# adaLN modulation in pieces inside the first feed-forward, on eight cores of Trainium2

## Chip, cores and metric

One Trainium2 chip, eight of its cores, one program on all of them. Each core takes one prompt sequence of 2048 tokens and 16 decode tokens. The metric is the device time of one execution in microseconds (us), that of the slowest core; lower is better.

## The reference, cut to what matters

One layer of a decoder trunk: feed-forward, mixer, feed-forward, each inside a norm, a modulation and a gate. The modulation is one product of the conditioning vectors (one for the prompt, 16 for the decode tokens: 17 columns) with w_ada, a matrix of 1024 x 9216:

```python
mod = (jax.nn.silu(c) @ w_ada + b_ada).reshape(c.shape[0], N_MOD, 1, D_MODEL)
sh1, sc1, g1, shm, scm, gm, sh2, sc2, g2 = [mod[:, i] for i in range(N_MOD)]
h = modulate(rms_norm(x, ln_ffn1_pre), sh1, sc1)
x = x + 0.5 * g1 * rms_norm(swiglu(h, ffn1_w_gate, ffn1_w_up, ffn1_w_down), ln_ffn1_post)
...
```

Of the nine vectors the first feed-forward needs shift and scale (sh1, sc1) at its start and the gate (g1) at the end of its first half; the other six belong to the mixer and the second feed-forward.

## The kernel before

The kernel is written with a small helper class that records for each tile who wrote and read it, and places semaphore waits from that. Each engine runs its instructions in the order of the program. All matmuls go through line 181, all activations through line 192, all DMA issues through line 175, so the profile tells them apart by tiles. DMAs of x, cT and the small inputs are issued by the sync queue (SP); all weights are issued by GpSimd (Pool), which casts them from f32 to bf16 on the way. A DMA issue waits in its queue until its target buffer is free, and what stands behind it in the queue waits too.

*Opening (lines 297 to 337).* SP issues the constants, the decode tokens, the four 2 MB blocks of x (tile xT_sb) and last cT. ACT computes silu of cT. w_ada is loaded in nine column blocks of 1024, each by eight DMAs of [128, 1024] (256 KB as bf16), into two buffers; PE does 8 x 8 matmuls of 128x128 weights by 17 columns for each block, into three PSUM banks. DVE then adds the bias for all 72 column groups (modT) and makes the six coefficient tiles (Acoef, Gcoef). A barrier over all engines ends the stage.

*Feed-forward (ffn, lines 342 to 478), called twice.* It works in two halves of two blocks of 512 tokens. prenorm_s and prenorm (lines 370 to 393) compute the norm with matmuls by a matrix of constants (ones_d) and apply Acoef and shift. The gate/up loop (lines 401 to 428) runs over 11 pairs of j (jg): one DMA of w_gate and one of w_up, 512 KB each, into one of two buffers each (wg, wu); then for each j and each token block (bi) eight matmuls of gate and eight of up (128x512), silu on ACT and the product on DVE; in the first half also 16 matmuls with 16 decode columns for each j. One j and one block, 16 matmuls, is called a group below; a pair has four groups, and decode columns behind the second and fourth. The down loop (lines 430 to 450) runs over eight column groups of w_down with 22 matmuls for each block. PSUM banks 0 to 3 carry gate and up, 4 the norm sums and the decode columns, 5 to 7 are used in the down loop and the norm behind it.

*Mixer (line 481 on).* It loads w_in in tiles [128, 8, 128] through a ring of six buffers (w_ring) and w_out in tiles of the same shape through a ring of two (wo). Its decode part runs first, with matmuls of 16 columns.

Of the kernel before, what the change touches and what calls it, by code (L numbers as in the profile page):

```python
# [240 lines left out]
def _build(nc, es, stage):  # L241
# [35 lines left out]
    def SB(name, shape, dt=F32, stack=es):  # L277
        return stack.enter_context(nc.sbuf_tensor(name, shape, dt))
# [27 lines left out]
    kb.op(dve, lambda e: e.memset(eps_col[:], EPS), W=[eps_col])  # L306
    kb.op(dve, lambda e: e.memset(one_col[:], 1.0), W=[one_col])

    with contextlib.ExitStack() as ms:
        cT = SB("cT_sb", [128, 8, 17], F32, ms)  # L310
        siluT = SB("siluT", [128, 8, 17], BF16, ms)
        wada = [SB(f"wada{i}", [128, 8, 1024], BF16, ms) for i in range(2)]
        kb.dma(sp, "in", cT[:], cT_d.rearrange("(c p) t -> p c t", p=128), W=[cT])
        kb.A(siluT[:], cT[:], AF.Silu)
        wada_v = wada_d.rearrange("(c p) n -> p c n", p=128)
        for i in range(9):
            wb = wada[i % 2]
            for kcx in range(8):
                kb.dma(pool, "w", wb[:, kcx, :], wada_v[:, kcx, i * 1024:(i + 1) * 1024], W=[Sl(wb, kcx)])
            for fc in range(8):  # L320
                g = i * 8 + fc
                bank, off = g // 24, (g % 24) * 17
                for kcx in range(8):
                    kb.mm(Sl(pb[bank][:, off:off + 17], g), Sl(wb[:, kcx, fc * 128:(fc + 1) * 128], kcx),
                          siluT[:, kcx, :], start=(kcx == 0), stop=(kcx == 7))
        for bank in range(3):
            kb.tt(modT[:, bank * 24:(bank + 1) * 24, :],
                  Sl(pb[bank][:, 0:408].rearrange("p (g t) -> p g t", t=17)),
                  cst[:, C_BADA + bank * 24:C_BADA + (bank + 1) * 24, None].broadcast_to([128, 24, 17]),
                  ALU.add)  # L330
        for l in range(3):
            lnpre = cst[:, C_LN + 16 * l:C_LN + 16 * l + 8, None].broadcast_to([128, 8, 17])
            lnpost = cst[:, C_LN + 16 * l + 8:C_LN + 16 * l + 16, None].broadcast_to([128, 8, 17])
            kb.stt(Acoef[l][:], modT[:, (3 * l + 1) * 8:(3 * l + 2) * 8, :], 1.0, lnpre, ALU.add, ALU.mult)
            kb.stt(Gcoef[l][:], modT[:, (3 * l + 2) * 8:(3 * l + 3) * 8, :], 0.5 if l != 1 else 1.0, lnpost,
                   ALU.mult, ALU.mult)
        barrier(kb)

    def shift(l):
        return modT[:, (3 * l) * 8:(3 * l + 1) * 8, :]  # L340
# [1 line left out]
    def ffn(l, fi, last):  # L342
        A, G, sh = Acoef[l], Gcoef[l], shift(l)
        with contextlib.ExitStack() as fs:
# [13 lines left out]
            rs = SB(f"rs{fi}", [128, NS], F32, fs)  # L358
            sgs = SB(f"sgs{fi}", [128, NS], F32, fs)

            hT = [Sl(hy[:, b * 2048:(b + 1) * 2048].bitcast(BF16).rearrange("p (c t) -> p c t", t=512), b)
                  for b in range(2)]
            yv = [Sl(hy[:, 4096:8192].rearrange("p (c t) -> p c t", t=512), 2),
# [31 lines left out]
            for half in range(2):  # L395
                blks = [2 * half, 2 * half + 1]
                if half == 0:
                    prenorm_s()
                for bi, blk in enumerate(blks):
                    prenorm(blk, bi)  # L400
                for jg in range(NJ // 2):
                    wgb, wub = wg[jg % 2], wu[jg % 2]
                    kb.dma(pool, "w", wgb[:], wg_v[:, :, jg * 256:(jg + 1) * 256], W=[wgb])
                    kb.dma(pool, "w", wub[:], wu_v[:, :, jg * 256:(jg + 1) * 256], W=[wub])
                    for jj in range(2):
                        j = 2 * jg + jj
                        js = slice(jj * 128, (jj + 1) * 128)
                        for bi in range(2):
                            n = cnt["n"]
                            cnt["n"] += 1  # L410
                            pg, pu = pb[n % 2], pb[2 + n % 2]
                            for kcx in range(8):
                                kb.mm(pg[:], wgb[:, kcx, js], Sl(hT[bi].ap[:, kcx, :], bi), kcx == 0, kcx == 7)
                            for kcx in range(8):
                                kb.mm(pu[:], wub[:, kcx, js], Sl(hT[bi].ap[:, kcx, :], bi), kcx == 0, kcx == 7)
                            s = sg[n % 2]
                            kb.A(s[:], pg[:], AF.Silu)
                            kb.tt(Sl(actT[bi][:, j, :], j), s[:], pu[:], ALU.mult)
                        if half == 0:
                            o = 64 + 32 * (j % 2)  # L420
                            psg = Sl(pb[4][:, o:o + NS], ("sg", j % 2))
                            psu = Sl(pb[4][:, o + NS:o + 2 * NS], ("su", j % 2))
                            for kcx in range(8):
                                kb.mm(psg, wgb[:, kcx, js], hsT[:, kcx, :], kcx == 0, kcx == 7)
                            for kcx in range(8):
                                kb.mm(psu, wub[:, kcx, js], hsT[:, kcx, :], kcx == 0, kcx == 7)
                            kb.A(sgs[:], psg, AF.Silu)
                            kb.tt(Sl(actsT[:, j, :], j), sgs[:], psu, ALU.mult)
                pend = []
                for dc in range(8):  # L430
                    wdb = wd[dc % 2]
                    kb.dma(pool, "w", wdb[:], wd_v[:, :, dc * 128:(dc + 1) * 128], W=[wdb])
                    for bi in range(2):
                        m = cnt["m"]
                        cnt["m"] += 1
                        py = pb[5 + m % 2]
                        for j in range(NJ):
                            kb.mm(py[:], wdb[:, j, :], Sl(actT[bi][:, j, :], j), j == 0, j == NJ - 1)
                        while pend:
                            pend.pop(0)()  # L440
                        kb.A(Sl(yv[bi].ap[:, dc, :], *yv[bi].slots), py[:], AF.Copy)
                        s = sq[cnt["q"] % 4]
                        cnt["q"] += 1
                        kb.A(s[:], py[:], AF.Square)
                        pend.append(lambda s=s, bi=bi, dc=dc: kb.mm(pb[4][:, :] if bi == 0 else pb[7][:, :], ones_d[:],
                                                                   s[:], start=(dc == 0), stop=(dc == 7), inc=True))
                    if half == 0:
                        psy = Sl(pb[3][:, dc * NS:(dc + 1) * NS], ("ys", dc))
                        for j in range(NJ):
                            kb.mm(psy, wdb[:, j, :], Sl(actsT[:, j, :], j), j == 0, j == NJ - 1)  # L450
                while pend:
                    pend.pop(0)()
                for bi, blk in enumerate(blks):
                    cols = slice(blk * 512, (blk + 1) * 512)
                    stp = pb[4][:, :] if bi == 0 else pb[7][:, :]
                    r = rstd[cnt["r"] % 2]
                    cnt["r"] += 1
                    kb.rsqrt(r[:], stp, eps_col[:])
                    for dc in range(8):
                        t = tmp[cnt["t"] % 2]  # L460
                        cnt["t"] += 1
                        kb.stt(t[:], Sl(yv[bi].ap[:, dc, :], *yv[bi].slots), G[:, dc, 0:1], r[:], ALU.mult, ALU.mult)
                        kb.tt(Sl(xT[:, dc, cols], blk), Sl(xT[:, dc, cols], blk), t[:], ALU.add)
                    if last:
                        kb.dma(sp, "out", yT_dv[:, :, cols], Sl(xT[:, :, cols], blk), R=[Sl(xT, blk)])
                if half == 0:
                    ysv = pb[3][:, 0:8 * NS].rearrange("p (c t) -> p c t", t=NS)
                    kb.cp(sm[0][:], Sl(ysv, *[("ys", dc) for dc in range(8)]))
                    kb.tt(sqs[:], sm[0][:], sm[0][:], ALU.mult)
                    for c in range(8):  # L470
                        kb.mm(pb[2][:, 0:NS], ones_d[:], sqs[:, c, :], start=(c == 0), stop=(c == 7), inc=True)
                    kb.rsqrt(rs[:], pb[2][:, 0:NS], eps_col[:])
                    kb.tt(sm[1][:], sm[0][:], rs[:, None, :].broadcast_to([128, 8, NS]), ALU.mult)
                    kb.tt(sm[2][:], sm[1][:], G[:, :, 1:17], ALU.mult)
                    kb.tt(xsT[:], xsT[:], sm[2][:], ALU.add)
                    if last:
                        kb.dma(sp, "out", ysT_d.rearrange("(c p) t -> p c t", p=128), xsT[:], R=[xsT])
# [563 lines left out]
```

How the kernel before makes its waits and increments, by code:

```python
    def _wait(self, eng, need):  # L125
        for src, cnt in need.items():
            if eng.seen.get(src, 0) >= cnt:
                continue
            eng.h.wait_ge(src.sem, cnt * (16 if isinstance(src, _Chan) else 1))
            eng.seen[src] = cnt
# [15 lines left out]
    def op(self, eng, fn, R=(), W=(), inc=True):  # L146
        if self.dry:
            return
        R = self._keys(R)
        W = self._keys(W)
        self._wait(eng, self._deps(eng, R, W))
        ins = fn(eng.h)
        if inc:
            ins.then_inc(eng.sem, 1)
            eng.count += 1
            tok = (eng, eng.count)
        else:
            tok = (eng, eng.count + 1)
        self._register(tok, R, W)
# [64 lines left out]
    def finish(self):  # L224
        for ch in self.chans.values():
            if self.sp.seen.get(ch, 0) < ch.count:
                self.sp.h.wait_ge(ch.sem, ch.count * 16)
        for e in (self.pe, self.act, self.dve, self.pool):
            if e.count:
                self.sp.h.wait_ge(e.sem, e.count)
# [702 lines left out]
def barrier(kb):  # L933
    engs = [kb.pe, kb.act, kb.dve, kb.pool, kb.sp]
    for e in engs:
        for o in engs:
            if o is not e and o.count and e.seen.get(o, 0) < o.count:
                e.h.wait_ge(o.sem, o.count)
                e.seen[o] = o.count
        for ch in kb.chans.values():
            if ch.count and e.seen.get(ch, 0) < ch.count:
                e.h.wait_ge(ch.sem, ch.count * 16)
                e.seen[ch] = ch.count
    kb.res.clear()
```

## Time and profile before

| what | value |
|---|---|
| median of 2 runs | 2288.73 us (2284.08 to 2293.39) |
| profiled execution, own time | 2292.29 us |
| its span (first to last instruction, slowest core) | 2290.9 us |
| spans of the eight cores | 2266.8 to 2290.9 us |
| mean granted TensorE clock of the cores | 0.822 to 0.832 |
| PE matmuls busy | 1452.0 us, 63% |
| DVE, ACT, Pool busy | 734.4, 661.6, 300.5 us |
| read from HBM | 274.13 MB |

How to read it: the clock is a share of full speed; at 1.0 TensorE runs at 2.4 GHz, at 0.5 at 1.2 GHz. In the rows, PE is a matmul, SPq an issue in the sync queue. "x8" is a count, the first number the start or the stretch in us from the span's start, and what stands in square brackets is how long the engine was idle just before, and what ended it. DMA sizes are those written (bf16 where the load casts); what is read as f32 is twice that.

### The profile page before, as it was taken

What the parts mean: (1) busy time and instruction counts of PE and PEld (TensorE: products, weight loads), DVE (VectorE), ACT (ScalarE), POOL (GpSimd) and SP (SyncE); (2) the same over time, 40 slices, a digit from 0 to 9 for tenths busy, and PEclk for the clock granted to TensorE, in tenths of its full rate; (3) what the DMA queues carried; (4) which work ended last, traced back from release to release, by engine and by line L of the source; (5) the groups of instructions that cost most, each with busy time, mean ns of one, the idle gap of its engine ahead of it and who ended that gap; (6) DMA issues with size and microseconds to landing.
All of it is one profiled execution on the core that took longest, in us unless ns stands there. A gap on an engine that the chain in (4) does not pass through costs nothing.

```text
span 2290.9 us, 24273 instructions; the slowest of 8 cores (2266.8 to 2290.9 us)
## 1 busy us (share of the span) xinstructions
PE 1452.0 (63%) x8289; PEld 674.6 (29%) x8289; DVE 734.4 (32%) x1201; ACT 661.6 (29%) x1066; POOL 300.5 (13%) x358
## 2 busy tenths in 40 slices
PE   0126999839999012464555456546448999479993
PEld 0112444314444011131122123113214444234441
DVE  0003220051210414466377276266532220432103
ACT  0005111241112002454354345345342112241121
POOL 1220110101110220210111111111010111001110
PEclk9998999959999555676777777677669999789997
DMA  9894666705565795843356356344144566625763
GB/s 205 138 149 56 74 69 61 84 0 74 74 69 51 99 104 96 79 43 32 33 51 60 32 56 60 33 46 47 15 54 52 71 70 64 124 37 74 81 63 86
DMA packets 390151, 158.46 MB, mean 69 GB/s; under 512 B 264976, under 2 KB 372496, under 8 KB 390032
## 3 DMA queue, kind: packets, MB, share of 16 engines
q0 software_dynamic: 359200, 130.31, 51.6%
q1 hardware_dynamic: 30832, 26.61, 4.2%
q8 instruction: 69, 1.13, 0.2%
q14 instruction: 50, 0.41, 0.1%
HBM read 274.13 MB, written 13.05 MB: 125 GB/s over the span
## 4 chain that ended last, share of the span: by engine, by line
PE 56%; DVE 12%; DMA 11%; ACT 9%; issue 8%; SPq 2%; POOL 0%; DVEq 0%; ACTq 0%; POOLq 0%
PE pb L181 55%; DMA wada<-w_ada 4%; DMA w_ring<-w_in 4%; DVE tmp L209 3%; DVE xT_sb L197 3%; SPq L175 2%; DMA wo<-w_out 2%; DVE mtmp L209 1%; DMA wd<-w_down 1%; ACT hy L192 1%; PE pb L185 1%; ACT L192 1%; ACT T L192 1%; DVE Zs L213 1%; ACT Sbf L192 1%
## 5 line engine op out<-in xcount | busy, mean ns | idle before, releaser
L181 PE MATMUL pb<-hy,wg 128*128 128x512 bf16 x1408 | 340.3, 385 | 23.4 <-ACT hy L192 23.4
L181 PE MATMUL pb<-hy,wu 128*128 128x512 bf16 x1408 | 334.4, 380 | 0.0
L181 PE MATMUL pb<-actT,wd 128*128 128x512 bf16 x1408 | 315.3, 380 | 3.7 <-DMA wd<-w_down 3.6
L197 DVE TENSOR_TENSOR actT<-sg,pb 128x512 bf16<-128x512 f32 x176 | 121.1, 688 | 491.7 <-PE pb L181 479.9
L181 PE MATMUL pb<-mhT,w_ring 128*128 128x512 bf16 x768 | 190.5, 410 | 63.3 <-ACT mhT L192 56.6
L192 ACT ACTIVATE sg<-pb 128x512 f32<-128x512 f32 x176 | 105.1, 597 | 434.3 <-PE pb L181 434.3
L181 PEld LDWEIGHTS pb<-hy,wg 128*128 128x128 bf16 x1408 | 135.7, 99 | 185.0 <-issue 33.9
L181 PEld LDWEIGHTS pb<-hy,wu 128*128 128x128 bf16 x1408 | 138.4, 98 | 168.7 <-issue 4.6
L181 PEld LDWEIGHTS pb<-actT,wd 128*128 128x128 bf16 x1408 | 137.0, 98 | 167.6 <-issue 6.1
L175 POOL DMA_DIRECT2D w_ring<-w_in x120 | 106.1, 886 | 453.3 <-PE pb L181 384.1
L209 DVE SCALAR_TENSOR_TENSOR tmp<-hy,Gcoef,rstd 128x512 f32<-128x512 f32 x64 | 47.7, 745 | 343.2 <-ACT rstd L192 343.2
L192 ACT ACT_TABLE_LOAD x50 | 64.2, 1283 | 223.8 <-DMA cT_sb<-cT 68.6
L181 PEld LDWEIGHTS pb<-mhT,w_ring 128*128 128x128 bf16 x768 | 78.4, 104 | 168.6 <-issue 94.2
L175 POOL DMA_DIRECT2D wg<-w_gate x44 | 38.6, 877 | 676.0 <-PE pb L181 637.7
L181 PE MATMUL pb<-siluT,wada 128*128 128x17 bf16 x576 | 24.6, 175 | 144.1 <-DMA wada<-w_ada 73.7
L192 ACT ACTIVATE hy<-pb 128x512 f32<-128x512 f32 x64 | 38.2, 597 | 266.3 <-PE pb L181 266.3
L181 PE MATMUL pb<-mixT,wo 128*128 128x512 bf16 x256 | 84.3, 488 | 22.0 <-DVE mixT L197 18.9
L181 PE MATMUL pb<-sq,ones_d 128*128 128x512 bf16 x128 | 56.9, 472 | 51.3 <-ACT sq L192 51.0
L175 POOL DMA_DIRECT2D wd<-w_down x32 | 43.0, 1348 | 316.6 <-PE pb L181 307.4
L181 PE MATMUL pb<-qT,Sbf 128*128 128x64 bf16 x128 | 30.0, 234 | 84.8 <-ACT Sbf L192 84.8
L175 POOL DMA_DIRECT2D wo<-w_out x40 | 35.0, 878 | 356.6 <-PE pb L181 348.1
L192 ACT ACTIVATE T<-pb 128x512 f32<-128x512 f32 x64 | 37.7, 596 | 149.0 <-PE pb L181 148.9
(198 smaller groups left out, 1497.3 us busy)
## 6 DMA issues: line engine op xcount, KB each, us to landing
w_ring<-w_in POOLq DMA_DIRECT2D x120, 256.0 KB, 7.4
wg<-w_gate POOLq DMA_DIRECT2D x44, 512.0 KB, 8.1
wu<-w_up POOLq DMA_DIRECT2D x44, 512.0 KB, 9.6
wd<-w_down POOLq DMA_DIRECT2D x32, 704.0 KB, 8.6
wada<-w_ada POOLq DMA_DIRECT2D x72, 256.0 KB, 12.2
wo<-w_out POOLq DMA_DIRECT2D x40, 256.0 KB, 4.7
xT_sb<-xT SPq DMA_DIRECT2D x4, 2048.0 KB, 43.3
yT<-xT_sb SPq DMA_DIRECT2D x4, 2048.0 KB, 7.0
```

Of the source, the lines that this page charges most:

```text
L175: qeng.h.dma_start(out=_ap(out), in_=_ap(in_)).then_inc(ch.sem, 16)
L181: self.op(self.pe, lambda e: e.matmul(_ap(out), _ap(lhsT), _ap(rhs), start=start, stop=stop), R=[lhsT, rhs], W=[out], inc=inc)
L185: self.op(self.pe, lambda e: e.transpose(_ap(out), _ap(in_), _ap(ident)), R=[in_, ident], W=[out], inc=inc)
L192: self.op(self.act, lambda e: e.activation(out=_ap(out), in_=_ap(in_), func=func, **kw), R=[in_, bias, scale], W=[out])
L197: self.op(eng, lambda e: e.tensor_tensor(_ap(out), _ap(in0), _ap(in1), op), R=[in0, in1], W=[out])
L209: self.op(eng, lambda e: e.scalar_tensor_tensor(_ap(out), _ap(in0), _ap(sc), _ap(in1), op0, op1), R=[in0, sc, in1], W=[out])
L213: self.op(self.dve, lambda e: e.tensor_tensor_scan(_ap(out), _ap(d0), _ap(d1), _ap(init), op0, op1), R=[d0, d1, init], W=[out])
```

## The change

The opening's stage with its two buffers, its three adds and its barrier is taken out; cT is still issued behind x. The product with w_ada is cut into 72 pieces of 128 columns. mod_prefetch issues a piece's load, one DMA of [128, 8, 128], into a ring of three buffers; mod_piece issues loads up to three pieces from its own, does its eight matmuls of 17 columns into one of the PSUM banks 5 to 7, and adds the bias for its column group on DVE; behind the last piece of a scale or a gate it makes the coefficient tile. Pieces 0 to 15 run at the start of the first feed-forward, the other 56 two at a time behind each group of its gate/up loop, until they are used up in the seventh pair of j.

```diff
-    with contextlib.ExitStack() as ms:
...
-        wada = [SB(f"wada{i}", [128, 8, 1024], BF16, ms) for i in range(2)]
...
-        for i in range(9):
-            wb = wada[i % 2]
-            for kcx in range(8):
-                kb.dma(pool, "w", wb[:, kcx, :], wada_v[:, kcx, i * 1024:(i + 1) * 1024], W=[Sl(wb, kcx)])
...
-        barrier(kb)
+    mod_state = {"ring": None, "order": list(range(72)), "issued": 0, "done": 0, "nbank": 0}
+
+    def mod_prefetch(upto):
+        ring = mod_state["ring"]
+        while mod_state["issued"] < min(upto, 72):
+            n = mod_state["issued"]
+            g = mod_state["order"][n]
+            kb.dma(pool, "w", ring[n % len(ring)][:], wada_v[:, :, g * 128:(g + 1) * 128], W=[ring[n % len(ring)]])
+            mod_state["issued"] += 1
...
+    def mod_piece(banks):
+        n = mod_state["done"]
+        if n >= 72:
+            return False
+        ring = mod_state["ring"]
+        mod_prefetch(n + len(ring))
+        g = mod_state["order"][n]
+        wb = ring[n % len(ring)]
+        bank = banks[mod_state["nbank"] % len(banks)]
+        mod_state["nbank"] += 1
+        for kcx in range(8):
+            kb.mm(bank[:, 0:17], wb[:, kcx, :], siluT[:, kcx, :], start=(kcx == 0), stop=(kcx == 7))
+        kb.ts(Sl(modT[:, g, :], g), bank[:, 0:17], cst[:, C_BADA + g:C_BADA + g + 1], ALU.add)
+        mod_state["done"] += 1
...
+            if fi == 0:
+                mod_state["ring"] = [SB(f"wada{i}", [128, 8, 128], BF16, fs) for i in range(3)]
+                for _ in range(16):
+                    mod_piece([pb[5], pb[6], pb[7]])
...
                             kb.A(s[:], pg[:], AF.Silu)
                             kb.tt(Sl(actT[bi][:, j, :], j), s[:], pu[:], ALU.mult)
+                            if fi == 0:
+                                mod_piece([pb[5], pb[6], pb[7]])
+                                mod_piece([pb[5], pb[6], pb[7]])
```

Below, the pieces of a pair's four groups are called a0, b0 to a3, b3.

## Rows read from the trace of the kernel before

**Rows 1.** Chain that ended last, opening: start us, us, what.

```profile
18.71 22.06 SPq L175
40.81 12.05 SPq L175
52.91 15.63 DMA cT_sb<-cT
68.61 1.28 ACT L192
77.15 13.48 DMA wada<-w_ada
...
203.54 180.03 PE pb L181 x1175
```

**Rows 2.** Busy time by stretch (stretch, length, engines, then PEclk, DMA share, GB/s).

```profile
45.00:50.00 5.00, 0.00 (x0) 0.00 (x0) 0.00 (x0) 0.00 (x0) 0.00 (x0) 1.00 0.99 339
72.00:171.00 99.00, 22.96 (x549) 19.04 (x545) 3.10 (x9) 0.00 (x0) 29.59 (x56) 1.00 0.98 149
203.50:384.00 180.50, 180.38 (x1177) 86.87 (x1178) 34.04 (x66) 35.79 (x75) 19.77 (x21) 0.99 0.58 65
```

**Rows 3.** Timeline of PE, first prenorm and start of the gate/up loop.

```profile
172.33 0.36 PE L181 MATMUL pb<-sqs,ones_d 128*128 128x16 bf16 x8 [3.60 <-ACT sqs L192]
...
193.79 1.89 PE L181 MATMUL pb<-hy,wg 128*128 128x512 bf16 x8
...
203.54 3.57 PE L181 MATMUL pb<-hy,wg 128*128 128x512 bf16 x8 [6.13 <-ACT hy L192]
...
208.75 0.35 PE L181 MATMUL pb<-hsT,wg 128*128 128x16 bf16 x8
...
209.16 1.89 PE L181 MATMUL pb<-hy,wg 128*128 128x512 bf16 x8
...
216.47 1.89 PE L181 MATMUL pb<-hy,wg 128*128 128x512 bf16 x8
```

**Rows 4.** Timeline, w_out for the decode tokens; last row: issue to landing, us.

```profile
906.14 0.36 PE L181 MATMUL pb<-mixs,wo 128*128 128x16 bf16 x8 [3.60 <-DMA wo<-w_out]
907.10 0.88 POOL L175 DMA_DIRECT2D wo<-w_out  x1 [3.82 <-PE pb L181]
...
911.86 0.36 PE L181 MATMUL pb<-mixs,wo 128*128 128x16 bf16 x8 [3.20 <-DMA wo<-w_out]
...
wo<-w_out POOLq DMA_DIRECT2D x1, 256.0 KB, 4.6
```

**Rows 5.** Timeline of PE, w_in for the decode tokens; last row: landing, 950 us.

```profile
790.53 0.36 PE L181 MATMUL pb<-mhsT,w_ring 128*128 128x16 bf16 x8 [5.31 <-DMA w_ring<-w_in]
...
835.84 0.36 PE L181 MATMUL pb<-mhsT,w_ring 128*128 128x16 bf16 x8 [1.05 <-DMA w_ring<-w_in]
837.29 0.36 PE L181 MATMUL pb<-mhsT,w_ring 128*128 128x16 bf16 x8 [1.09 <-DMA w_ring<-w_in]
...
w_ring<-w_in POOLq DMA_DIRECT2D x1, 256.0 KB, 7.0
```

**Rows 6.** Timeline of PE, a burst of modulation matmuls.

```profile
90.77 1.67 PE L181 MATMUL pb<-siluT,wada 128*128 128x17 bf16 x57 [1.31 <-DMA wada<-w_ada]
```

**Rows 7.** DMA issues at 172.5, 173.4 and 217.0 us: KB, issue to landing.

```profile
wg<-w_gate POOLq DMA_DIRECT2D x1, 512.0 KB, 9.9
wu<-w_up POOLq DMA_DIRECT2D x1, 512.0 KB, 12.0
...
wg<-w_gate POOLq DMA_DIRECT2D x1, 512.0 KB, 8.2
```

**Rows 8.** Timeline of PE, down loop of the first half.

```profile
405.38 4.91 PE L181 MATMUL pb<-actT,wd 128*128 128x512 bf16 x22 [0.61 <-DMA wd<-w_down]
...
438.94 6.59 PE L181 MATMUL pb<-actT,wd 128*128 128x512 bf16 x22 [1.96 <-DMA wd<-w_down]
```

**Rows 9.** Timeline of PE, w_out for the prompt's first block.

```profile
1084.12 0.58 PE L181 MATMUL pb<-msq,ones_d 128*128 128x512 bf16 x1 [1.38 <-ACT msq L192]
1084.50 3.51 PE L181 MATMUL pb<-mixT,wo 128*128 128x512 bf16 x8
...
1089.34 0.38 PE L181 MATMUL pb<-msq,ones_d 128*128 128x512 bf16 x1 [1.33 <-ACT msq L192]
1089.56 1.89 PE L181 MATMUL pb<-mixT,wo 128*128 128x512 bf16 x8
```

More of the change, by code:

```diff
@@ L307, in _build @@
     kb.op(dve, lambda e: e.memset(one_col[:], 1.0), W=[one_col])
-    with contextlib.ExitStack() as ms:
-        cT = SB("cT_sb", [128, 8, 17], F32, ms)
-        siluT = SB("siluT", [128, 8, 17], BF16, ms)
-        wada = [SB(f"wada{i}", [128, 8, 1024], BF16, ms) for i in range(2)]
-        kb.dma(sp, "in", cT[:], cT_d.rearrange("(c p) t -> p c t", p=128), W=[cT])
-        kb.A(siluT[:], cT[:], AF.Silu)
-        wada_v = wada_d.rearrange("(c p) n -> p c n", p=128)
-        for i in range(9):
-            wb = wada[i % 2]
-            for kcx in range(8):
-                kb.dma(pool, "w", wb[:, kcx, :], wada_v[:, kcx, i * 1024:(i + 1) * 1024], W=[Sl(wb, kcx)])
[L320 to L333, printed above, removed]
@@ new lines, in _build @@
+    cT = SB("cT_sb", [128, 8, 17], F32)
+    siluT = SB("siluT", [128, 8, 17], BF16)
+    kb.dma(sp, "in", cT[:], cT_d.rearrange("(c p) t -> p c t", p=128), W=[cT])
+    kb.A(siluT[:], cT[:], AF.Silu)
+    wada_v = wada_d.rearrange("(c p) n -> p c n", p=128)
+    mod_state = {"ring": None, "order": list(range(72)), "issued": 0, "done": 0, "nbank": 0}
[6 more added lines that the diff above has]
+            mod_state["issued"] += 1
@@ L334, in _build, with mod_coefs @@
+    def mod_coefs(l, which):
+        lnpre = cst[:, C_LN + 16 * l:C_LN + 16 * l + 8, None].broadcast_to([128, 8, 17])
+        lnpost = cst[:, C_LN + 16 * l + 8:C_LN + 16 * l + 16, None].broadcast_to([128, 8, 17])
+        if which == "A":
             kb.stt(Acoef[l][:], modT[:, (3 * l + 1) * 8:(3 * l + 2) * 8, :], 1.0, lnpre, ALU.add, ALU.mult)
+        else:
             kb.stt(Gcoef[l][:], modT[:, (3 * l + 2) * 8:(3 * l + 3) * 8, :], 0.5 if l != 1 else 1.0, lnpost,
                    ALU.mult, ALU.mult)
-        barrier(kb)
+    def mod_piece(banks):
[12 more added lines that the diff above has]
+        mod_state["done"] += 1
+        i = g // 8
+        if g % 8 == 7:
+            if i % 3 == 1:
+                mod_coefs(i // 3, "A")
+            elif i % 3 == 2:
+                mod_coefs(i // 3, "G")
+        return True
```

## The prediction

> **What bounds the kernel now.** Read first the chain of waits in order of time: it shows what ends last in each stretch. The opening is a chain of loads [rows 1]: the sync queue is held by the four 2 MB loads of x, cT lands at 52.91 + 15.63 = 68.5 us, then one load of w_ada after another, and the first main matmuls run only from 203.54. The busy time by stretch [rows 2] says what these loads are limited by: in 45 to 50 us x alone comes in at 339 GB/s, read and written as f32; in 72 to 171 us w_ada comes in at 149 GB/s written as bf16, so 298 GB/s read, with the DMA engines at 0.98. In 203.5 to 384 us PE is busy for 180.38 of 180.50 us while the DMA engines are at 0.58. So the opening is bound by DMA, the first gate/up pipeline by PE.
>
> The profiled execution took 2292.3 us (span 2290.9), 3.6 above the median of the runs shown; the sum is made against it.
>
> **What goes: the wait at the front.** Before, the first matmul behind the modulation starts at 172.33 [rows 3]. Afterwards 16 pieces (shift and scale of the first layer) stand ahead of it, each one load of 256 KB.
> (a) cT. Pool holds three w_ada loads ahead of cT instead of 16, since the fourth waits for the first piece's matmuls. 13 loads of 524 kB read as f32 are 6.8 MB, at 339 GB/s 20 us: cT lands at 48.5. Bounds: 44 (8.4 MB of x, 1.6 MB of the three pieces and 0.75 MB of constants at 339 GB/s make 31.7, and 12 to start, to issue and to land cT itself) and 68.5 (no change).
> (b) The rounds. Table load 1.28 [rows 1] and silu: the first pieces run 1.8 after cT. With a ring of three, piece n+3 is loaded only when piece n's matmuls are done. The nearest row is the decode part of w_out, the same 256 KB tile of 128x128 weights with a ring of two: matmuls end at 906.50, Pool issues at 907.10 (0.6 later), the load lands 4.6 after issue, the slot's matmuls start again at 911.86 [rows 4]; a round of 5.7. Three in flight land a little later; with more in flight 7.0 was seen [rows 5]. I take 5.2, so a round of 0.36 + 0.6 + 5.2 + 0.1 = 6.3 (bounds 5.7 and 8.1). Piece 15 is the first of the fifth round after pieces 0 to 2: 48.5 + 1.8 + 5 x 6.3 + 0.4 = 82.2.
> The first prenorm matmul stands right behind it on PE, with nothing late: x is there, the coefficients are needed 2.9 us later, and the gate/up weights, issued behind piece 14, have the prenorm's 21 us (172.33 to 193.79 [rows 3]). Gain 172.3 - 82.2 = 90. Bounds: 98 (44, 5.7) and 61 (68.5, 8.1).
>
> **What is added to the gate/up loop.** 56 pieces, eight in each of the first seven pairs of j. On PE a piece is eight 17-column matmuls; a burst runs 57 in 1.67 us [rows 6], so 0.23 each, 13 us in all, a small term. Their DVE adds (one per piece) and Pool's longer issues (0.88 each) stand beside idle time: in the loop DVE is busy for 34 and Pool for 20 of 180 us [rows 2]; on the path either would cost one instruction, under 1 us, per wait. The cost is in the order of Pool's queue. Before, the weights of the next pair were issued as soon as their buffer was free, a whole pair (two j of 7.31, 209.16 to 216.47 [rows 3]: 14.62 us) ahead. Now eight w_ada issues stand between, and the last waits for PE: the load of piece n+2 waits for piece n-1. Call T the end of the seventh piece of a pair. Only then does Pool issue piece b0 of the next pair, then wg, then wu, then a1. All of the next pair waits on PE for wg.
> - wg is issued at T + 0.6 + 0.9 = T + 1.5. As the first of a burst of four such loads it landed 9.9 after issue, alone 8.2; the second of the burst, issued 0.88 later, 12.0 after, so 3.0 behind the first [rows 7]. Loads of the pieces' shape follow each other at 1.45 (835.84 to 837.29 [rows 5]). With one piece ahead I take 10.8: wg at T + 12.3, wu at T + 15.3.
> - TensorE's clock: after idle 6.13 the first eight matmuls took 3.57 us (1.2 GHz), then 1.89 for eight (2.4 GHz) [rows 3]; after idle 1.96 a run of 22 took 6.59 against 4.91 after idle 0.61 [rows 8]. So gate of the first group takes 3.4 to T + 15.8, up 1.8 to T + 17.6. Two pieces: 18.0.
> - Second group 3.45 (half of 7.31 less 0.41 for the decode columns): 21.5. Its second piece's load was issued only at T + 17.8 + 0.6, lands 4.6 later: a stall of 1.4, to T + 23.3. Decode columns 0.41 (208.75 to 209.16 [rows 3]): 23.7.
> - Third and fourth groups with their pieces: T + 31.3. Whether the stall of 1.4 drops the clock is open: idle of 1.38 stood before eight matmuls at 3.51, idle of 1.33 before eight at 1.89 [rows 9]. Half of 1.7 is added: T + 32.1.
> A pair then takes 32.1 in place of 14.6, +17.5, at six boundaries: 105. The first pair has its weights: 8 x 0.21 and one stall of 1.4, 3.1. At the seventh boundary the issue comes one group (3.9) earlier since w_ada is used up: its first group ends at T + 13.7 in place of T + 4.1 (last piece, decode columns, one group), 9.6. Sum 118. After it Pool is ahead again, and the down phase and all that follows is untouched.
> Bounds of a boundary: +12.3, where wg lands as alone (T + 9.7), wu does not hold, and no clock is lost, and +27, where the clock stays at 1.2 GHz through the pair (the second rival).
>
> A rule against the change: the pieces are read in runs of 128 elements, where before they had 1024. The w_in loads of that shape followed each other at 1.45 [rows 5], which is not slower than the old loads (56 in 99 us, 1.8 each [rows 2]), so I price the shorter runs at nothing. By the Trainium skill, DMA: Bandwidth & Descriptors, Specifications, writes below 512 B are short of line rate; by that alone pieces would come slower, which is the third rival; the trace does not bear it out at this rate of reading.
>
> **Sum.** 2292.3 - 90 + 118 = 2320 for such an execution; less 3.6, 2317 as a median. This is 1.2% above before, inside the 2% that a measurement of this kernel can tell.
>
> **Rivals.**
> First: the waits at the boundaries are short. The loads land as alone, a boundary costs 12.3, the sum 6 x 12.3 + 3 + 6 = 83 against a gain of 98: 2274. For it: wg 8.2 in [rows 7], DMA half idle in the loop. Against: four loads are issued together there. It decides where a pair takes under 27.5 us.
> Second, slower: the clock. If PE, which is now busy for half of each pair, stays at 1.2 GHz through it, up adds 1.7, the three later groups 3.4 each, the stall of 1.4 and the 0.8 go: +9.8 at six boundaries and 12 in the first pair, 71 in all: 2388. It begins where a clock lost at a stall does not return within one group; from about 3 us more per boundary the change is slower by over 2%. For it: eight matmuls at 3.51 behind a short idle [rows 9]. Against: 3.4 us after each restart the rows run at 2.4 GHz again [rows 3, 8]. The Trainium skill, TensorE: Matmul & The Clock Gate, HAM oscillation, says that a loop that waits for its weights between short bursts is throttled anew at every burst; the rows agree with one loss per restart, 1.7, which the sum has.
> Third, slower: loads. If short runs, or eight cores reading at once, double a piece's share of the DMA engines from 1.5 to 3.1, a round takes 2.9 more (five: 14.5) and each boundary 3.1 more: +33, 2350. For it: an idle of 5.31 before one w_in load in the same stretch, while other loads ran beside it [rows 5]. Against: the 1.45 there.
> Fourth: cT lands no earlier (what holds the sync queue is its own issue: 12.05 us for one load of x [rows 1]): the gain is 70, 2337.
>
> **Chances and range.** Forecast (2295 to 2335) 0.47; first 0.20; second 0.12; third 0.13; fourth 0.03; something that hides the boundaries outright, faster by over 2%, 0.05. Range 2278 to 2356: it leaves out the second, the lower end of the first and the outright gain. Faster by over 2%: 0.05; slower by over 2% (above 2334.5): 0.28; between: 0.67.
>
> **What would show it.** Right: cT lands near 48, the first main matmul starts near 104; seven times PE idles 10 to 13 us for w_gate in the first half's gate/up, with Pool issuing wg right after a wait on PE; that stretch takes about 300 us in place of 180; from the down phase on all is as before, shifted by some 28 us. Wrong: wg issued well ahead of its use, landings of wg far from 10.8, a granted clock near 0.5 through the loop, or w_ada pieces as the main releaser of PE.

## The result, and the profile after

The changed kernel takes 2318.11 us (median of 11 runs) against 2288.29 us before (10 runs, repeated with it). In some executions, whatever the kernel, the cores of one or both dies run slower, and the ratios below leave those out. Here the ratio is 1.0118, with a 95% interval of 1.0093 to 1.0143: 1.2% slower, at the predicted 2317 and inside the 2% that count as no change. The profiled execution took 2328.5 us, span 2327.1.

The total is the difference of two terms of some 100 us each, so it says little by itself; the stages have to be read. First the page after: the span, and from its groups the waits of PE in gate and for the pieces (columns as in the page's part 5: busy, mean ns, idle before and who ended it).

```profile
span 2327.1 us, 24325 instructions; the slowest of 8 cores (2289.5 to 2327.1 us)
...
L181 PE MATMUL pb<-hy,wg 128*128 128x512 bf16 x1367 | 348.5, 397 | 75.2 <-DMA wg<-w_gate 50.6
...
L181 PE MATMUL pb<-siluT,wada 128*128 128x17 bf16 x576 | 23.5, 172 | 112.4 <-DMA wada<-w_ada 59.0
...
wada<-w_ada POOLq DMA_DIRECT2D x72, 256.0 KB, 6.0
```

Waits of PE for w_gate, 50.6 us, are new; before, no group of gate in this loop waited for a load. The 59.0 us for w_ada fall in part into the front; 25.7 of them lie in the loop. Then the chain that ended last, in order of time (start us, us, what), which answers to [rows 1]:

```profile
33.46 17.26 DMA cT_sb<-cT
...
53.45 5.63 DMA wada<-w_ada
60.23 5.91 DMA wada<-w_ada
67.29 9.97 DMA wada<-w_ada
...
140.03 8.68 DMA wg<-w_gate
...
156.38 4.51 DMA wada<-w_ada
...
172.41 7.63 DMA wg<-w_gate
...
190.97 5.59 DMA wada<-w_ada
...
202.66 8.02 DMA wg<-w_gate
...
320.59 10.14 DMA wg<-w_gate
```

cT now lands at 33.46 + 17.26 = 50.7 in place of 68.5, and the chain goes on through pieces up to the sixteenth. From 140 us it goes through w_gate once per pair of j, but in each pair also through one load of a piece, of 4.3 to 6.6 us: a second chain of waits, which the experiments take apart. The same stretch in PE's timeline, against [rows 3]:

```profile
91.25 0.36 PE L181 MATMUL pb<-sqs,ones_d 128*128 128x16 bf16 x8
...
112.43 2.51 PE L181 MATMUL pb<-hy,wg 128*128 128x512 bf16 x8
...
149.34 3.19 PE L181 MATMUL pb<-hy,wg 128*128 128x512 bf16 x7 [10.17 <-DMA wg<-w_gate]
152.33 3.03 PE L181 MATMUL pb<-hy,wu 128*128 128x512 bf16 x8
155.20 0.55 PE L181 MATMUL pb<-siluT,wada 128*128 128x17 bf16 x16
155.60 1.89 PE L181 MATMUL pb<-hy,wg 128*128 128x512 bf16 x8
...
161.13 0.35 PE L181 MATMUL pb<-siluT,wada 128*128 128x17 bf16 x8 [1.73 <-DMA wada<-w_ada]
...
173.28 0.35 PE L181 MATMUL pb<-siluT,wada 128*128 128x17 bf16 x8 [2.34 <-DMA wada<-w_ada]
180.67 3.19 PE L181 MATMUL pb<-hy,wg 128*128 128x512 bf16 x7 [6.64 <-DMA wg<-w_gate]
```

The prenorm's first matmul is at 91.25 in place of 172.33. From pair to pair (149.34 to 180.67, and so on to 304.04) it is 30.9 us on the mean of five. And Pool's queue at the first boundary shows why:

```profile
139.17 0.87 POOL L175 DMA_DIRECT2D wada<-w_ada  x1 [2.78 <-PE pb L181]
140.03 0.88 POOL L175 DMA_DIRECT2D wg<-w_gate  x1
140.90 0.89 POOL L175 DMA_DIRECT2D wu<-w_up  x1
141.76 0.90 POOL L175 DMA_DIRECT2D wada<-w_ada  x1
```

Pool has waited 2.78 us for PE with a w_ada load in hand; the weights leave behind it, at 140.03, when PE has nothing left but the end of the pair.

Over the cores of the two profiled executions (medians), the first main matmul moves from 192.1 to 107.8, 84 us earlier, and the time from there to the first matmul of the down loop grows from 169.5 to 278.5, by 109. That is 25 us of the some 30. By the same medians the shift is still 25 us when the second feed-forward starts (1701.3 and 1726.8 us) and 28 at its last down matmul; what adds 3 us there was not found. The table gives these stages for all kernels (one profile each, on its slowest core: start of the prenorm, start of the first main matmul, start of the down loop, from the views by tile). Within one profile the loops of the eight cores differ by up to 15 us, so a few us between two kernels say little:

```
kernel             prenorm  first main  down   loop   ratio to before (95%)
before               172.3     193.8    362.7  168.9  1
after                 91.2     112.4    391.2  278.8  1.0118 (1.0093 to 1.0143)
weights_first         89.3     110.5    373.0  262.5  1.0055 (1.0018 to 1.0092)
ring8                 87.4     108.6    373.0  264.4  1.0042 (1.0019 to 1.0066)
wf_ring8              85.2     106.4    329.9  223.5  (too few runs for an interval)
wf_wide               82.0     103.2    326.5  223.3  0.9826 (0.9802 to 0.9849)
spread_only           91.7     112.6    393.3  280.7  1.0121 (1.0101 to 1.0141)
wf_spread             89.0     110.2    347.6  237.4  0.9943 (0.9924 to 0.9961)
ring8_spread          85.2     106.4    376.8  270.4  1.0057 (1.0031 to 1.0082)
wf_ring8_spread       88.4     109.2    309.7  200.5  0.9783 (0.9744 to 0.9821)
wf_wide_spread        79.2     100.2    292.6  192.4  0.9678 (0.9662 to 0.9695)
best                  55.0      76.2    271.1  194.9  0.9592 (0.9569 to 0.9614)
ct_first              81.0     102.2    380.3  278.1  1.0074 (1.0047 to 1.0101)
no_loads              86.3     107.5    287.8  180.3  (one run)
```

### The profile page after: what moved, and what is told of

The parts are those of the page before. It is cut to its first block, busy times and chain, and to the rows that moved or that the text cites. A ratio compares the mean times of both kernels' runs of the same rounds, so it can differ in the third digit from the quotient of the medians.

```text
span 2327.1 us, 24325 instructions; the slowest of 8 cores (2289.5 to 2327.1 us)
## 1 busy us (share of the span) xinstructions
PE 1460.7 (63%) x8152; PEld 678.9 (29%) x8289; DVE 746.3 (32%) x1270; ACT 662.1 (28%) x1066; POOL 324.9 (14%) x358
## 4 chain that ended last, share of the span: by engine, by line
PE 55%; DMA 13%; DVE 12%; issue 9%; ACT 9%; SPq 1%; POOL 0%; DVEq 0%; ACTq 0%; POOLq 0%
PE pb L181 54%; DMA w_ring<-w_in 4%; DMA wada<-w_ada 3%; DVE tmp L209 3%; DVE xT_sb L197 3%; DMA wg<-w_gate 2%; DVE mtmp L209 1%; DMA wd<-w_down 1%; SPq L175 1%; DMA wo<-w_out 1%; ACT hy L192 1%; PE pb L185 1%; ACT T L192 1%; ACT L192 1%; DMA cT_sb<-cT 1%
## 5 line engine op out<-in xcount | busy, mean ns | idle before, releaser
L181 PE MATMUL pb<-hy,wg 128*128 128x512 bf16 x1367 | 348.5, 397 | 75.2 <-DMA wg<-w_gate 50.6
L181 PE MATMUL pb<-hy,wu 128*128 128x512 bf16 x1378 | 339.6, 387 | 1.8 <-issue 0.4
L181 PE MATMUL pb<-actT,wd 128*128 128x512 bf16 x1378 | 326.0, 393 | 7.3 <-DMA wd<-w_down 5.1
L181 PEld LDWEIGHTS pb<-actT,wd 128*128 128x128 bf16 x1408 | 140.3, 101 | 180.3 <-issue 59.9
L175 POOL DMA_DIRECT2D wada<-w_ada x72 | 63.3, 881 | 244.5 <-PE pb L181 240.4
L181 PE MATMUL pb<-mixT,wo 128*128 128x512 bf16 x248 | 73.2, 441 | 21.1 <-DVE mixT L197 18.8
```

Of the source, the lines that this page charges most:

```text
L175: qeng.h.dma_start(out=_ap(out), in_=_ap(in_)).then_inc(ch.sem, 16)
L181: self.op(self.pe, lambda e: e.matmul(_ap(out), _ap(lhsT), _ap(rhs), start=start, stop=stop), R=[lhsT, rhs], W=[out], inc=inc)
```

## The experiments

### What the pieces cost without their loads

```diff
-        while mod_state["issued"] < min(upto, 72):
+        while mod_state["issued"] < min(upto, 18):
```

> Edit: of the 72 w_ada loads only the first 18 are issued; the pieces in the gate/up loop run on what lies in the ring, so the modulation from the gate of the first feed-forward on is computed from other columns of w_ada. Matmuls and adds of all 72 pieces stay. Theory A: what PE and DVE do for a piece is cheap, eight matmuls at 0.21; the loop from the first main matmul to the first down matmul takes 169 + 12 = 181 us in place of 279, no wait for w_gate over 1 us, in all some 2220. Rival C (the interruption itself: 56 times 17-column matmuls between the main ones, with their adds on DVE ahead of the products and the clock falling): the loop stays above 230 us, 2270 or more.

The kernel leaves out 54 of the 72 loads. Measured: 2209.57 us in one run, a loop of 180.3 us, and no wait of PE for w_gate in it. Theory A's 181 holds, rival C is out: 56 pieces with their adds cost 11 us of 169 (0.2 each), and neither the interruption nor DVE's adds cost more. The other 98 us of the change's loop come with the loads: their place in the queue, or their traffic.

### The order alone, the ring alone, both

weights_first issues the next pair's weights ahead of a pair's pieces:

```diff
+                def w_issue(jg):
+                    if jg < NJ // 2:
+                        kb.dma(pool, "w", wg[jg % 2][:], wg_v[:, :, jg * 256:(jg + 1) * 256], W=[wg[jg % 2]])
+                        kb.dma(pool, "w", wu[jg % 2][:], wu_v[:, :, jg * 256:(jg + 1) * 256], W=[wu[jg % 2]])
+
+                w_issue(0)
                 for jg in range(NJ // 2):
                     wgb, wub = wg[jg % 2], wu[jg % 2]
-                    kb.dma(pool, "w", wgb[:], wg_v[:, :, jg * 256:(jg + 1) * 256], W=[wgb])
-                    kb.dma(pool, "w", wub[:], wu_v[:, :, jg * 256:(jg + 1) * 256], W=[wub])
+                    w_issue(jg + 1)
```

> Edit: the loads of w_gate and w_up for the next pair of j are issued at the start of a pair, ahead of that pair's eight w_ada loads; nothing else changes. Theory A (Pool's queue order: the weights stand behind w_ada loads that wait for PE): the six full waits of PE for w_gate of 6.6 to 10 us and the seventh of 3.5 vanish, a pair with pieces takes 18 to 20 us in place of 30.9 (eight loads at 1.5 and 6 us of weights on the DMA engines make 18, PE itself 16.3), seven pairs save some 80: 2240, between 2225 and 2255. Rival B (the added traffic itself: the DMA engines or the memory can't bring weights and w_ada in this time, whatever the order): pairs stay above 28 us, 2295 or more.

ring8 keeps the order and gives the pieces eight buffers, in the half of hy that lies idle during gate/up:

```diff
-                mod_state["ring"] = [SB(f"wada{i}", [128, 8, 128], BF16, fs) for i in range(3)]
+                mod_state["ring"] = [Sl(hy[:, 4096 + i * 512:4608 + i * 512].bitcast(BF16)
+                                        .rearrange("p (c n) -> p c n", n=128), ("r", i)) for i in range(8)]
...
```

> Edit: the ring of w_ada pieces has eight buffers instead of three (they lie in the half of the tile hy that is not used during gate/up); the order of issue in the code is unchanged, so the load of piece n+7 waits for piece n-1. Theory A (queue order): a deeper ring moves no issue of w_gate, so the six waits for w_gate of 6 to 10 us stay; only the stalls for a piece in the second group go (1.3 to 1.9 each, 6 x 1.7 with a part of the clock's loss: 10 to 15), and at the front eight pieces are there when cT lands (8 later, with five more loads ahead of it) and eight follow at 1.6 to 2.4 us: prenorm at some 75 to 80 in place of 91. Sum 2285 to 2300. Rival D (the depth of the ring is what costs): the waits for w_gate go too, pairs of 18 to 20 us, 2215 to 2240.

Both gave back little: 1.0055 and 1.0042, loops of 262.5 and 264.4. The waits of PE (view of waits, 105 to 400 us: who waited for what, us in total, times, longest) tell what happened. First the changed kernel, then weights_first, then ring8:

```profile
PE pb L181 <- DMA wg<-w_gate: 50.6, 7, 10.2
PE pb L181 <- DMA wada<-w_ada: 25.7, 16, 3.1
```

```profile
PE pb L181 <- DMA wada<-w_ada: 58.5, 22, 6.2
```

```profile
PE pb L181 <- DMA wg<-w_gate: 68.9, 6, 11.7
```

With the weights first, the waits for w_gate are gone to the last one, as theory A said, and the waits for pieces have more than doubled: with three buffers, the pieces' loads now stand behind 1 MB of weights. With the deep ring, the pieces never make PE wait, and six boundaries wait longer for w_gate, 11.5 us each in place of 7.2 over seven. Two chains of waits stand beside each other, of nearly the same length; taking one away shows the other. Theory A's 2240 for weights_first was a miss by 60 us (its mechanism was there, its price was not), and rival B's statement, pairs above 28 us, fitted, though not shown by it to be a matter of traffic. ring8 fell where A had put it (2298.45 in 2285 to 2300).

Both edits together:

> Edit: both edits of weights_first and ring8 together: weights issued one pair ahead, and eight w_ada buffers. Each alone took away the wait it was aimed at (w_gate; the pieces) and left a pair at 28.5 to 30 us. Theory A (the two waits are only latency of issues that come late, and hide each other): with both gone a pair takes 18 to 22 us and the whole 2240 to 2255. Theory E (DMA engines: in the loop their share stood at 0.98 to 1.09 at 100 to 110 GB/s in all three kernels, and 3.15 MB per pair at that rate are 29 us whatever the order): a pair stays at 27 to 30 us, the whole at 2280 to 2298, and PE waits for w_ada pieces.

Measured: 2262.7 us in the profiled run, a loop of 223.5 us, 24.4 us per pair from the third on (pairs start at 149.32, 174.57, 198.01, 223.55 and 247.11), between the two theories. Up to 146 us PE waits for no load; then it waits for pieces again, 33.0 us in six waits:

```profile
PE pb L181 <- DMA hy<-w_ada: 33.0, 6, 8.6
```

So both chains of waits were real (55 us of the loop go with the two edits, 16 and 14 with one), and behind them there is a third limit: 3.15 MB per pair in 24.4 us, 129 GB/s. The changed kernel, with 3.15 MB in 30.9 us or 102 GB/s, had not reached it. It shows as a limit of the transfers for these loads: with this order and ring the rows stay at 131 to 132 GB/s from 150 us on, as long as pieces are left, with dense pieces (first row) and with thinned ones (second; wf_ring8_spread below), while longer runs (third; wf_wide_spread) pass it. Whether the length of the runs or the number of loads sets it was not tested apart.

```profile
150.00:200.00 50.00, 36.30 (x323) 18.56 (x322) 9.45 (x31) 5.51 (x12) 18.81 (x22) 0.85 1.47 132
```

```profile
150.00:200.00 50.00, 44.78 (x367) 22.46 (x371) 10.76 (x31) 7.79 (x17) 17.41 (x20) 0.97 1.33 132
```

```profile
150.00:200.00 50.00, 46.22 (x406) 23.85 (x410) 11.47 (x33) 8.09 (x17) 8.23 (x10) 1.00 1.18 150
```

### The same four with thinner traffic

The dense pieces let traffic and order look alike, so the four were repeated with the 56 pieces thinned out over all 44 groups, where a pair carries 2.4 MB in place of 3.15:

```diff
-                            if fi == 0:
-                                mod_piece([pb[5], pb[6], pb[7]])
-                                mod_piece([pb[5], pb[6], pb[7]])
+                            if fi == 0 and half == 0:
+                                for _ in range((n + 1) * 56 // 44 - n * 56 // 44):
+                                    mod_piece([pb[5], pb[6], pb[7]])
```

> Edit: the change as it is (weights issued behind the pieces, ring of three, runs of 128), but the 56 pieces are spread over all 44 groups of the first half. Theory A (each boundary costs the landing of w_gate issued late, whatever the traffic): now ten boundaries carry the wait in place of seven, 7 to 9 us each with 2 of the clock, the loop takes 275 to 300 us: 2315 to 2340. Theory E (the loop lasts as long as its transfers: 26.2 MB at the 100 to 110 GB/s of the changed kernel's loop): 238 to 262 us in place of 280: 2278 to 2302, and the waits for w_gate shrink below 5 us.

2313.81 us, ratio 1.0121, a loop of 280.7 us: theory A, whose 275 to 300 holds for the loop while its sum starts 1 us too high; theory E's 238 to 262 fails. PE's waits:

```profile
PE pb L181 <- DMA wg<-w_gate: 73.6, 10, 12.5
...
PE pb L181 <- DMA wada<-w_ada: 0.4, 1, 0.4
```

Ten boundaries, ten waits, and the pieces make nobody wait. A quarter less traffic per pair has gained nothing. But 26.2 MB in 281 us could still be what three loads in flight bring, so the other three corners followed (edits as above, put together):

> Edit: as spread_only (ring of three, runs of 128, pieces over 44 groups), and the weights issued a pair ahead. With the same loads in the same groups, spread_only had a loop of 280.7 us, ten waits for w_gate (73.6 us), pairs of some 24 us and 91 GB/s; with order and ring both changed it was 200.5. Theory A (order alone): the waits for w_gate go, the ring of three is enough for five pieces in a pair: loop 195 to 215, 2230 to 2250. Theory G (the ring: three loads in flight bring no more than 90 to 100 GB/s, so the 26.2 MB of the loop take 260 us or more whatever the order): loop above 250, 2285 or more, PE waiting for pieces.

> Edit: as spread_only, with eight buffers, and the weights still issued behind the pieces. Theory A: the ten waits for w_gate stay at 6 to 11 us each, the loop at 270 to 295, 2300 to 2320 (the front gains a few us). Theory G: with more loads in flight the loop falls to 200 to 225, 2235 to 2260.

> Edit: as wf_ring8 (weights a pair ahead, eight buffers, runs of 128), and the pieces spread over 44 groups. It differs from wf_wide_spread (loop 192 us, 2213) in the length of the runs and the number of loads alone. Theory E with short runs as the cause: 26.2 MB at 97 to 110 GB/s, a loop of 238 to 270 us, 2255 to 2290. Theory F (short runs come at 131 GB/s too once enough loads are queued, as 3.15 MB in 24 us in wf_ring8): 200 to 212 us, 2218 to 2240.

With the same loads in the same groups, the loop takes 280.7 as the change orders it, 270.4 with eight buffers alone, 237.4 with the weights first alone, 200.5 with both. ring8_spread is theory A's (270 to 295; 2300.01), and its ten waits for w_gate stay:

```profile
PE pb L181 <- DMA wg<-w_gate: 65.2, 10, 8.8
```

wf_spread lies between A and G (2277.23; both missed): no wait for w_gate is left, but three buffers are too few even for five pieces in a pair:

```profile
PE pb L181 <- DMA wada<-w_ada: 37.1, 13, 5.9
```

wf_ring8_spread is theory F's in the loop (200.5, and 2240.22 right at the upper end of its sum). So the order in Pool's queue is worth 43 us of the loop by itself and 70 once the ring is deep; the ring 10 by itself and 37 once the order is right. The medians over the eight cores say the same: 39, 67, 8 and 37. In this loop neither thinner traffic nor a deeper ring made up for the order.

### The length of the runs

wf_wide loads four pieces at once, in runs of 512 elements, into two buffers in the idle half of hy, with weights_first's order:

```diff
...
-            kb.dma(pool, "w", ring[n % len(ring)][:], wada_v[:, :, g * 128:(g + 1) * 128], W=[ring[n % len(ring)]])
+            kb.dma(pool, "w", ring[m % 2], wada_v[:, :, m * 512:(m + 1) * 512], W=[ring[m % 2]])
...
```

> Edit: as weights_first, and w_ada comes in 18 loads of [128, 8, 512] (runs of 512 elements in place of 128, four pieces each) into two buffers that lie where ring8 had its eight; the pieces' matmuls and adds are the same and stand in the same places. Theory E with short runs as the cause (w_ada at 90 to 97 GB/s in runs of 128, 149 in the old runs of 1024): eight pieces cost 13 to 14 us of the DMA engines in place of 22, a pair takes 22 to 25 us, the 16 pieces at the front some 10 us less; 2235 to 2265. If it is bytes and not runs (or the order alone): a pair stays at 28 to 30 and the whole at 2280 to 2300.

> Edit: as wf_wide, and the 56 pieces are spread over all 44 groups of the first half (one, sometimes two behind a group) instead of two behind each of the first 28. If the DMA engines bind and runs are the cause: the first half's loop then has 56 x 1.7 + 11 x 9.4 = 199 us of transfers beside 181 us of PE, so it takes 190 to 210 us in place of 280: 2210 to 2245, faster than before by 2 to 3%. If short runs don't matter (2.7 per piece): 254 us of transfers, and 2275 or more.

wf_wide: ratio 0.9826, 2247.58 us, as theory E expected; but its loop is 223.3 us, the same as with eight short buffers (223.5), so the loop does not show that runs were the cause there: with two buffers of four pieces PE waits for the landing of a whole megabyte (29.3 us in six waits). Spread, the two forms can be told apart: 192.4 us in long runs, 200.5 in short ones, 2213.25 against 2240.22. They differ in the length of the runs, but also in the number of loads and in when a buffer comes free, so the 8 us are not shown to be the runs' alone. Their busy time over the loop (last columns: granted clock, share of the DMA engines, GB/s), wf_ring8_spread first, then wf_wide_spread:

```profile
117.00:305.00 188.00, 171.26 (x1417) 86.53 (x1440) 42.86 (x123) 32.27 (x67) 59.66 (x67) 0.96 1.29 124
```

```profile
108.00:290.00 182.00, 168.61 (x1419) 86.48 (x1442) 43.11 (x123) 32.26 (x67) 28.98 (x32) 0.98 1.04 130
```

With short runs the packets take 1.29 of the DMA engines' time at 124 GB/s, with longer ones 1.04 at 130: 30% more packet time for the same bytes. (The share adds up the times of all packets, and in these rows it passes 1.) At the front, in 64 to 75 us, w_ada alone comes in, and the rates themselves differ; wf_ring8 and then wf_wide:

```profile
64.00:75.00 11.00, 1.10 (x24) 0.89 (x24) 0.70 (x3) 0.00 (x0) 6.55 (x8) 1.00 1.34 103
```

```profile
64.00:75.00 11.00, 1.16 (x32) 1.02 (x32) 0.90 (x4) 0.00 (x0) 0.35 (x1) 1.00 1.03 143
```

But short runs are not slow in themselves. In the kernel before, w_in and w_out come in tiles of the same shape, in packets under 512 B. While Pool issues nine loads of w_in (first row) they come at 128 GB/s; in five us behind its last issue, which ended at 832 us (second row), at 181, more than the 149 of the old w_ada loads with runs of 1024 [rows 2]:

```profile
815.00:830.00 15.00, 2.89 (x64) 2.37 (x64) 0.00 (x0) 0.00 (x0) 7.41 (x9) 0.50 1.36 128
834.00:839.00 5.00, 1.08 (x24) 0.92 (x25) 0.00 (x0) 0.00 (x0) 0.00 (x0) 0.50 1.81 181
```

So what slows the short loads at the front stays open: the runs, the four times as many issues, or what the other cores read at that moment; no run takes these apart.

wf_wide_spread's forecast of 190 to 210 us for the loop and 2210 to 2245 held. Its premise, that pieces in short runs cost 2.7 us each and the loop 254 us of transfers, did not: wf_ring8_spread carried the same in 200.5.

### The front

```diff
     for blk in range(4):
...
+    kb.dma(sp, "in", cT[:], cT_d.rearrange("(c p) t -> p c t", p=128), W=[cT])
     for blk in range(4):
         kb.dma(sp, "in", xT[:, :, blk * 512:(blk + 1) * 512], xT_dv[:, :, blk * 512:(blk + 1) * 512],
```

(ct_first; the line is moved up, not doubled, with the two tiles that it needs.)

> Edit: in the sync queue cT is issued ahead of the four blocks of x instead of behind them; the loop is unchanged. My term for the front says that the first pieces wait for cT, which waits for x: cT lands below 12 us, the 16 pieces then load while x comes in, more slowly (before, 16 such loads beside x took some 50 us), and prenorm starts at 60 to 70 in place of 91; the loop costs the same: 2288 to 2300. Rival: bytes decide and not order (x and 16 pieces are 16.8 MB read, 50 us at 339 GB/s, and with only three loads in flight beside x a round takes three times as long): prenorm starts at 85 or later, 2310 to 2320.

Ratio 1.0074, 2304.83 us, outside both intervals, between them. cT is issued at 2.43 but takes 19.1 us to land, and beside x the pieces come slowly. PE's timeline:

```profile
23.36 0.37 PE L181 MATMUL pb<-siluT,wada 128*128 128x17 bf16 x8 [23.36 <-ACT siluT L192]
28.37 0.37 PE L181 MATMUL pb<-siluT,wada 128*128 128x17 bf16 x8 [4.64 <-DMA wada<-w_ada]
37.82 0.37 PE L181 MATMUL pb<-siluT,wada 128*128 128x17 bf16 x8 [9.09 <-DMA wada<-w_ada]
45.83 0.37 PE L181 MATMUL pb<-siluT,wada 128*128 128x17 bf16 x8 [7.64 <-DMA wada<-w_ada]
53.63 0.37 PE L181 MATMUL pb<-siluT,wada 128*128 128x17 bf16 x8 [7.44 <-DMA wada<-w_ada]
```

Of 29 us won at cT, 10 are left at the prenorm. The version best therefore also takes x's third and fourth block out of the way, on top of wf_wide_spread:

```diff
+                for blk in range(2, 4):
+                    kb.dma(sp, "in", xT[:, :, blk * 512:(blk + 1) * 512], xT_dv[:, :, blk * 512:(blk + 1) * 512],
+                           R=[Sl(modT[:, 15, :], 15)], W=[Sl(xT, blk)])
```

> Edit: as wf_wide_spread, and at the front cT is issued ahead of x, and the third and fourth block of x, which the first half doesn't use, are issued behind the sixteenth piece's bias. ct_first alone brought cT to about 21 us but prenorm only from 91 to 81, since 16.8 MB of x and w_ada were read beside each other. If bytes set the front: 8.4 MB of w_ada and 4.2 MB of x are 37 us at 339 GB/s, prenorm starts at 45 to 55, 25 to 35 us before wf_wide_spread, and 4.2 MB of x come beside the loop for up to 12: 2180 to 2215. If the pieces' own chain of waits sets it: prenorm at 70 or later, and within 10 us of wf_wide_spread.

Ratio 0.9592 (0.9569 to 0.9614), 2190.35 us: 4.1% faster than before and some 5% faster than the change. Prenorm starts at 55.0, 24 us before wf_wide_spread's, the loop takes 194.9. That is what the reading by bytes forecast for the prenorm (45 to 55) and for the whole (2180 to 2215); its 25 to 35 us were missed by one, and the other reading, the pieces' own chain with 70 or later, is out. Its front in PE's timeline, four wide loads for sixteen pieces:

```profile
28.26 1.31 PE L181 MATMUL pb<-siluT,hy 128*128 128x17 bf16 x32 [28.26 <-ACT siluT L192]
33.66 1.22 PE L181 MATMUL pb<-siluT,hy 128*128 128x17 bf16 x32 [4.10 <-DMA hy<-w_ada]
47.87 1.23 PE L181 MATMUL pb<-siluT,hy 128*128 128x17 bf16 x32 [12.98 <-DMA hy<-w_ada]
53.91 1.23 PE L181 MATMUL pb<-siluT,hy 128*128 128x17 bf16 x32 [4.82 <-DMA hy<-w_ada]
54.99 0.36 PE L181 MATMUL pb<-sqs,ones_d 128*128 128x16 bf16 x8
```

## Why the prediction was right, point by point

The mechanism that it rests on, the place of w_gate in Pool's queue, is shown by the four kernels with thinner traffic. That the number came out within 1 us is luck: two terms of the sum were off by 6 to 9 us in opposite directions.

- *cT (48.5).* 50.7 on the profiled core. Right: with 13 loads of w_ada behind it, cT came 18 us earlier. The fourth rival, no gain, is out.
- *The rounds (6.3 each).* Mis-sized. From piece 0 at 52.54 to piece 15 at 91.03 five rounds took 38.5 us on the profiled core, 7.7 each; one of them took 11.1, since a load landed only 10.0 us after its issue, the others 6.8 to 7.1. Over the eight cores a round is 6.3 to 7.7, 7.0 by the median. The model row, with the same shape and runs, had landed in 4.6; why these loads took longer is not shown. The gain at the front was 81 us on the profiled cores and 84 by the medians, not 90.
- *Short runs at no price.* Too simple, and not settled. The 1.45 us between two w_in loads [rows 5] is a true pace, 181 GB/s with PE waiting for each load, but of a stretch in which Pool issued nothing more: its last w_in issue was at 829.42, its last of all ended at 832. In the front of the changed kernel two loads follow each other at 1.43 at times, yet a piece takes 2.6 us on the mean. The rule of the Trainium skill (DMA: Bandwidth & Descriptors, Specifications: the least transfer for line rate is 512 B) would have the shorter writes come slower; the front agrees (103 against 143 GB/s), the 181 GB/s in packets under 512 B do not. The third rival's doubling was too much: a round took 0.7 more than the sum had by the median, not 2.9.
- *A boundary (+17.5).* 30.9 us per pair in place of 32.1: +16.3. wg was issued where the text put it (T + 1.5, once T + 1.8). At the first six boundaries it landed 7.4 to 8.7 us after issue in place of 10.8, close to the first rival's 8.2. Gate and up behind it took 5.3 to 5.9 us in place of 5.2, since the clock came back only within up (3.03 against 1.89). The stall of 1.4 for a piece in the second group was 1.2 to 1.7. The text had no stall in the third group, where later pairs lose 0.4 to 1.4, nor one at the pair's last piece; the latter, of 0.8 to 3.1, hides behind the wait for w_gate. PE idled for w_gate 10.2 us at the first boundary and 6.6 to 8.0 at the next five, where 10 to 13 were forecast. So the first rival is out although its landing was right: the pair stays above its 27.5.
- *The seventh boundary (9.6) and the loop (+118).* The seventh waited 3.5 us for w_gate, and its first group ended some 9 us behind T in place of 13.7: +5. The loop as a whole grew by 109 to 110. With the front 6 to 9 too good and the loop 8 to 9 too bad, 28 stood for a measured 30.
- *The clock (second rival).* Out as a state of the whole loop: the granted clock is 0.83 over the pairs with pieces (150 to 320 us, last row of this document), not near 0.5. Each wait for w_gate costs one loss, 1.9 to 2.4 us over the two products in the first six (the sum had 1.7), and the group behind it runs at 1.89 for eight matmuls; in some pairs a piece's stall costs a second one (3.03 at 162.14, 3.32 at 321.59). The Trainium skill (TensorE: Matmul & The Clock Gate, HAM oscillation) describes a loop that is throttled anew at each burst behind a wait for a load; these rows agree.
- *PE's share (0.23 per piece).* Right: 11 us by no_loads.
- *What the sum could not tell.* It charged the order 105 us, and issuing the weights first returned 16 (43 with thinner traffic). The ring of three holds a second chain of waits of nearly the same length, and behind both stands a limit of the transfers at 24 us per pair. A sum over the last wait gives the time of a kernel, not the worth of removing that wait.

## What to carry to other kernels

When work with its own loads is put between the steps of a loop, look first at what its issues do to the order of the queue: a load that waits for an engine's progress holds up the weights behind it, and these must be issued a step ahead. Then check the other limits in turn (the depth of the ring, the form of the loads, how thinly the work is spread), since each hides the next; here the order alone left the kernel 0.5% slower than before, with longer loads it was 1.7% faster, spread as well 3.2%, and with a reordered front 4.1%. And take the pace of a load from a stretch that issues as the new loop will: the 1.45 us were true, but in the changed kernel's front they held only between a few neighbouring loads.

## What was not expected of the hardware

- A share of the DMA engines near 1 was no proof that they bind. The changed kernel's loop (second row, 150 to 320 us) had 0.98 at 100 GB/s; with eight buffers and the weights first (wf_ring8, first row) loads of the same shape, as dense, came at 129 GB/s with 1.42:

```profile
150.00:270.00 120.00, 89.48 (x801) 45.81 (x800) 23.07 (x75) 13.78 (x30) 37.92 (x44) 0.86 1.42 129
```

```profile
150.00:320.00 170.00, 109.29 (x891) 54.75 (x900) 26.47 (x82) 15.76 (x34) 47.55 (x55) 0.83 0.98 100
```

- A load of 68 KB in rows of 68 bytes (cT) took 16 to 24 us from issue to landing (15.6 before and 17.3 after, behind x; 19.1 in ct_first and 24.0 in best, issued ahead of x), where 2 MB of y leave in 7.2.
